# PSUM banks chosen by the planner, a new order of the first loads, and late output tiles placed among the up-projection pairs

### Which function is being tuned?

```python
def reference(x, norm_mix_pre, w_in, ..., w_down, norm_ffn_post):
    h = rmsnorm(x, norm_mix_pre[l])
    proj = h @ w_in[l]                                # [q | k | v | u], 512 each
    q, k = rope(q), rope(k)
    y_attn = moba_attention(q, k, v)
    y_pool = pool_mixer(u, w_pool[l], b_pool[l], pool_scale[l])
    mix = jnp.concatenate([y_attn, y_pool], axis=-1) @ w_out[l]
    x = x + rmsnorm(mix, norm_mix_post[l])
    h = rmsnorm(x, norm_ffn_pre[l])
    f = conv_ffn(h, w_up[l], conv_w[l], conv_b[l], w_down[l])
    return x + rmsnorm(f, norm_ffn_post[l])
```

### What does the change do?

1. A PSUM bank (or pair) is no longer given by a ring or a fixed rule when an operation is recorded. A `Use` names candidate banks, and the scheduler picks the one free earliest when it places the first matmul of that use; the earlier owner's operations become dependences.
2. Weight casts, evictions of transposes and of v and u may go to ScalarE or VectorE (`either`); the scheduler takes whichever is free. Its cost model of transfers gets other rates.
3. The identity and the triangle come as the first transfer of ScalarE's queue, in f32, and are cast by VectorE; before, GpSimd's queue loaded and converted them. The column gain moves to SyncE's queue behind the second x tile.
4. All eight weight pieces are asked for ahead of x tiles 4 to 7 and the second rope table, which now wait until the readers of the fourth staging buffer's first content are done. The pool constants wait for a weight too.
5. v and u of group 0 are recorded ahead of the norms of group 1, in two halves of 256 columns, one for each weight piece.
6. Output tiles 12 to 15 are recorded among the up pairs, behind pairs 2, 4, 6 and 8, instead of ahead of all. The up weights get six buffers instead of four, and the down weights are loaded five pairs later.

The core of the diff:

```diff
+class Use:
+    def __init__(self, cands):
+        self.cands = cands
+        self.ids = None
+        self.ops = []
+        self.left = 0
+        self.b = [Buf(excl=True) for _ in cands[0]]
...
+    def either(self, fns, n, kinds=None, **kw):
+        o = self.op("act", None, n=n, **kw)
+        o["alts"] = {e: (fns[e],) + self.cost(e, n, (kinds or {}).get(e)) for e in fns}
+        return o
...
+            if any(u.ids is None for u in o["uses"]):
+                u = [u for u in o["uses"] if u.ids is None][0]
+                assert e == "pe"
+                free = [(max(freed.get(i, 0.0) for i in c), c) for c in u.cands
+                        if all(i not in owner or owner[i].left == 0 for i in c)]
+                if not free:
+                    blocked.append(o)
+                    continue
+                f, c = min(free)
+                if f > t + 1e-9:
+                    heapq.heappush(wait[e], (f, o["prio"], o["idx"], o))
+                    continue
+                u.ids = c
...
-        dma("act", "c0", [(gcol, gcol_d)], wr=[buf("gcol")], nbytes=4096)
-        dma("act", "c1", [(mk, mk_d), (colp, colp_d), (hm, hm_d)], wr=[buf("c1")], nbytes=60000)
-        dma("pool", "cst", [(cst, idtri_d)], wr=[buf("cst")], nbytes=131072, cast=True)
+        cstf = f32v(aT8, 256)
+        dma("act", "cst", [(cstf, idtri_d.rearrange("p a n -> p (a n)"))], wr=[buf("top8")], nbytes=131072)
+        op("dve", lambda e: e.tensor_copy(out=MEM[:, aCS:aCS + 128].bitcast(BF16), in_=cstf), rd=[buf("top8")], wr=[buf("cst")],
+           n=256)
...
         for tt in range(4):
             first_x(tt)
+            if tt == 1:
+                dma("sp", "c0", [(gcol, gcol_d)], wr=[buf("gcol")], nbytes=4096)
         load_w(0)
         dma("sp", "rp0", [(rpt[0], rope_d[0])], wr=[buf("rp0")])
         for n in range(1, 4):
             load_w(n)
-        for tt in range(4, 8):
-            first_x(tt)
-        dma("sp", "rp1", [(rpt[1], rope_d[1])], wr=[buf("rp1")])
-        dma("pool", "c2", [(poolA, poolA_d), (wpool, w_pool_d.rearrange("g i o -> i g o"))], wr=[buf("poolc")],
-            nbytes=1048576, cast=True)
...
         for n in range(4):
             cast_w(n)
             load_w(n + 4)
-        bulk.append(buf("ws3").w[-1])
+        for tt in range(4, 8):
+            first_x(tt, buf("ws3").pw)
+        bulk.append(xsrc[7][1].w[-1])
+        dma("sp", "rp1", [(rpt[1], rope_d[1])], wr=[buf("rp1")], deps=buf("ws3").pw)
+        dma("sp", "c1", [(mk, mk_d), (colp, colp_d), (hm, hm_d)], wr=[buf("c1")], nbytes=60000)
         qk_all(0)
-        norms(1)
+        dma("pool", "c2", [(poolA, poolA_d), (wpool, w_pool_d.rearrange("g i o -> i g o"))], wr=[buf("poolc")],
+            deps=list(buf("ws3").w), nbytes=1048576, cast=True)
         for n in range(4, 8):
             cast_w(n)
+        rest[0] = HI4
+        vu(0, 0)
+        vu(0, 1)
+        rest[0] = ALL8
+        norms(1)
+        rest[0] = HI4
...
-        ring = Ring([4, 5, 6, 7])
         qk_all(1)
-        vu(0, 0)
-        vu(0, 1)
...
-        for tt in range(8, 16):
+        for tt in range(8, 12):
             sec1(tt)
         sc.base = P_FFN
-        for n in range(4):
+        for n in range(6):
             load_wu(n)
...
+        def late(p):
+            if p in (2, 4, 6, 8):
+                sec1(11 + p // 2)
+
+        up_section(0, rp_al, alias_g, late)
```

More of the change, by code:

```diff
@@ L50, in all @@
         return self.r + self.w
+class Use:
[5 more added lines that the diff above has]
+        self.b = [Buf(excl=True) for _ in cands[0]]
+        for b in self.b:
+            b.use = self
 class Sched:
@@ L58 @@
            ("pool", "pool"): 0.148}
-    RATE = 300000.0
-    CAST = 230000.0
+    RATE = 320000.0
+    CAST = 215000.0
     def __init__(self, nc, st):
@@ L79, in _collect @@
             if eng == "pe":
-                ds += [h for h in b.w if h["eng"] == "pe"]
+                ds += [h for h in b.w if "pe" in h["alts"]]
         return ds
@@ L93, in _add @@
             b.w.append(o)
+        o["uses"] = []
+        for b in list(rd) + list(wr) + list(wp):
+            if b.use is not None and b.use not in o["uses"]:
+                o["uses"].append(b.use)
+                b.use.ops.append(o)
         return o
@@ L132, in dma @@
             self.dsem[key] = [self.st.enter_context(self.nc.semaphore("d_" + key)), 0]
-        o = dict(kind="dma", key=key, sig=False, seq=0, eng=queue, ndma=len(pairs), nbytes=nbytes, cast=cast,
-                 fn=lambda e: [e.dma_start(out=o_, in_=i_) for (o_, i_) in pairs],
-                 cost=(0.62 if queue == "pool" else 0.45) * len(pairs))
+        fn = lambda e: [e.dma_start(out=o_, in_=i_) for (o_, i_) in pairs]
+        o = dict(kind="dma", key=key, sig=False, seq=0, ndma=len(pairs), nbytes=nbytes, cast=cast,
+                 alts={queue: (fn, (0.62 if queue == "pool" else 0.45) * len(pairs), 0.0)})
         return self._add(o, raw, rd, wr, wp, prio)
     def schedule(self):
-        ops = [o for s in self.streams.values() for o in s]
+        ops = self.ops
         users = {id(o): [] for o in ops}
@@ L146, in schedule @@
             remaining[id(o)] = len(o["raw"])
-            ready[id(o)] = 0.0
+            ready[id(o)] = {e: 0.0 for e in o["alts"]}
         wait = {e: [] for e in self.streams}
@@ L151, in schedule @@
             if remaining[id(o)] == 0:
-                heapq.heappush(wait[o["eng"]], (0.0, o["prio"], o["idx"], o))
+                for e in o["alts"]:
+                    heapq.heappush(wait[e], (0.0, o["prio"], o["idx"], o))
         free_at = {e: 0.9 for e in self.streams}
@@ L156, in schedule @@
         self.est = 0.0
-        for _ in range(len(ops)):
+        owner = {}
+        freed = {}
+        blocked = []
+        for o in ops:
+            for u in o["uses"]:
+                u.left = len(u.ops)
+        done = 0
+        while done < len(ops):
             best = None
             for e in self.streams:
+                while avail[e] and "t0" in avail[e][0][2]:
+                    heapq.heappop(avail[e])
+                while wait[e] and "t0" in wait[e][0][3]:
+                    heapq.heappop(wait[e])
                 if avail[e]:
@@ L173, in schedule @@
             o = heapq.heappop(avail[e])[2]
+            if "t0" in o:
+                continue
[10 more added lines that the diff above has]
+                    heapq.heappush(wait[e], (f, o["prio"], o["idx"], o))
+                    continue
+                u.ids = c
+                seen = {id(d) for d in o["raw"]}
+                for i in c:
+                    if i in owner:
+                        o["raw"] += [d for d in owner[i].ops if id(d) not in seen]
+                        seen |= {id(d) for d in owner[i].ops}
+                    owner[i] = u
+            done += 1
+            o["eng"] = e
+            o["fn"], o["cost"], o["dur"] = o["alts"][e]
             free_at[e] = t + o["cost"]
             if o["kind"] == "dma":
-                line[e] = max(line[e], t + 1.2) + o["nbytes"] / (self.CAST if o["cast"] else self.RATE)
-                fin = max(line[e], free_at[e] + 0.8) + 0.8
+                busy = any(line[q] > t + 1.5 for q in line if q != e)
+                rate = self.CAST if o["cast"] else self.RATE
+                if busy and o["nbytes"] < 200000:
+                    line[e] = max(line[e], t + 1.2) + o["nbytes"] / rate
+                    fin = max(line[e], free_at[e]) + 7.5
+                else:
+                    line[e] = max(line[e], t + 1.2) + o["nbytes"] / (rate * (0.6 if busy else 1.0))
+                    fin = max(line[e], free_at[e] + 0.8) + 0.8
             else:
@@ L182, in schedule @@
             out[e].append(o)
-            for u in users[id(o)]:
[L184 to L190, removed]
+            for u in o["uses"]:
+                u.left -= 1
+                if e != "pe":
+                    for i in u.ids:
+                        freed[i] = max(freed.get(i, 0.0), fin + self.LAT[(e, "pe")])
+                if u.left == 0:
+                    for w in blocked:
+                        heapq.heappush(wait["pe"], (t, w["prio"], w["idx"], w))
+                    blocked = []
+            for u in users[id(o)]:
+                rdy = ready[id(u)]
+                for ue in rdy:
+                    if o["kind"] == "dma":
+                        lat = 0.15
+                    elif ue == e == "pe":
+                        lat = -o["dur"]
+                    else:
+                        lat = self.LAT.get((e, ue), 0.12)
+                    rdy[ue] = max(rdy[ue], fin + lat)
                 remaining[id(u)] -= 1
                 if remaining[id(u)] == 0:
-                    heapq.heappush(wait[u["eng"]], (ready[id(u)], u["prio"], u["idx"], u))
+                    for ue in rdy:
+                        heapq.heappush(wait[ue], (rdy[ue], u["prio"], u["idx"], u))
         self.streams = out
@@ L318, in build @@
```

(88 more changed lines are left out.)

192 lines of the change are left out of this document (94 added, 98 removed).

### What does the profiler show before the change?

How to read it: one execution, slowest core, us unless ns; L and a number is a source line. 1 busy time by engine, 2 the same in 40 slices (tenths; PEclk the granted TensorE clock), 3 DMA queues, 4 the chain that set the end, 5 groups by cost and what they waited for, 6 DMA issues and landing times.

```text
span 876.4 us, 13388 instructions; the slowest of 8 cores (869.3 to 876.4 us)
## 1 busy us (share of the span) xinstructions
PE 803.7 (92%) x4084; PEld 373.9 (43%) x4084; DVE 522.0 (60%) x727; ACT 416.7 (48%) x680; POOL 288.3 (33%) x312
## 2 busy tenths in 40 slices
PE   1748999998999899998799999999999999999995
PEld 1323554444444444443344444444444444444442
DVE  3668657835743555465678777722367777773222
ACT  3342687456777788853435444411134455451111
POOL 2445001402300354565636445411014444432100
PEclk9959998998999999999999999999999999999998
DMA  8977003101073333368567777513255445501221
GB/s 234 321 189 194 19 1 97 37 16 54 32 117 96 89 130 121 122 155 209 140 121 120 113 118 116 88 73 120 97 137 80 73 73 74 81 15 47 98 83 61
DMA packets 31429, 91.18 MB, mean 104 GB/s; under 512 B 4480, under 2 KB 10368, under 8 KB 30336
## 3 DMA queue, kind: packets, MB, share of 16 engines
q0 software_dynamic: 13360, 32.84, 24.3%
q1 hardware_dynamic: 17424, 57.38, 19.7%
q10 hardware_dynamic: 576, 0.11, 0.1%
HBM read 100.99 MB, written 16.78 MB: 134 GB/s over the span
## 4 chain that ended last, share of the span: by engine, by line
PE 79%; DVE 7%; DMA 6%; issue 4%; POOL 2%; ACT 1%; SPq 0%; DVEq 0%; POOLq 0%; ACTq 0%
PE ps L728 33%; PE ps L778 17%; PE ps L647 6%; PE ps L629 6%; PE ps L682 4%; PE ps L582 4%; PE ps L498 4%; DMA MEM<-w_vu 3%; DMA MEM<-w_qk 2%; PE ps L485 1%; DVE MEM L699 1%; DMA MEM<-w_up_r 1%; PE ps L634 1%; POOL MEM L450 1%; DVE MEM L479 1%
## 5 line engine op out<-in xcount | busy, mean ns | idle before, releaser
L728 PE MATMUL ps<-MEM 128*128 128x512 bf16 x1408 | 308.7, 380 | 4.8 <-DVE MEM L745 4.2
L728 PEld LDWEIGHTS ps<-MEM 128*128 128x128 bf16 x1408 | 137.6, 98 | 171.4 <-issue 9.5
L644 ACT ACTIVATE MEM<-ps 128x512 bf16<-128x512 f32 (+1 forms) x320 | 159.7, 535 | 78.7 <-PE ps L634 32.4
L735 ACT ACTIVATE MEM<-ps,MEM 128x1024 f32<-128x1024 f32 x88 | 105.8, 1204 | 155.4 <-PE ps L728 155.1
L778 PE MATMUL ps<-MEM 128*128 128x512 bf16 x704 | 152.3, 379 | 0.0
L760 POOL TENSOR_TENSOR MEM<-MEM 128x1024 bf16<-128x1024 f32 x44 | 103.6, 2355 | 128.6 <-DVE MEM L748 78.5
L738 DVE SCALAR_TENSOR_TENSOR MEM<-ps,MEM 128x1023 f32<-128x1023 f32 x88 | 112.6, 1282 | 44.0 <-ACT MEM L735 44.0
L629 PE MATMUL ps<-MEM 72*128 72x512 bf16 (+2 forms) x320 | 112.2, 358 | 11.0 <-DVE MEM L479 9.5
L741 DVE SCALAR_TENSOR_TENSOR MEM<-ps,MEM 128x1022 f32<-128x1022 f32 x88 | 112.5, 1281 | 8.7
L647 PE MATMUL ps<-MEM 128*128 128x512 bf16 (+2 forms) x320 | 111.7, 354 | 3.0 <-ACT MEM L644 1.6
L778 PEld LDWEIGHTS ps<-MEM 128*128 128x128 bf16 x704 | 68.8, 98 | 83.2 <-issue 0.3
(11 more groups left out here) (76 smaller groups left out, 706.1 us busy)
## 6 DMA issues: line engine op xcount, KB each, us to landing
MEM<-w_up_r POOLq DMA_DIRECT2D x44, 512.0 KB, 6.2
MEM<-x SPq DMA_DIRECT2D x32, 512.0 KB, 4.4
x1s<-MEM SPq DMA_DIRECT2D x16, 512.0 KB, 3.0
MEM<-x1s SPq DMA_DIRECT2D x16, 512.0 KB, 3.4
out<-MEM SPq DMA_DIRECT2D x16, 512.0 KB, 2.6
MEM<-w_down POOLq DMA_DIRECT2D x22, 256.0 KB, 6.9
MEM<-w_qk SPq DMA_DIRECT2D x4, 1024.0 KB, 22.3
MEM<-w_vu SPq DMA_DIRECT2D x4, 1024.0 KB, 24.1
```

Of the source, the lines that this page charges most:

```text
L644: op("act", lambda e, c0=c0, b=b, p=p: e.activation(out=PT[p][:, c0:512], in_=bk[b][:, c0:512], func=AF.Exp, scale=SCALE), rd=[bank[b]], w ...
L728: op("pe", lambda e, c=c, half=half, pr=pr, ws=ws, tb=tb: e.matmul(bk[2 * pr + tb], lhsT=wu[ws][:, c, half * 128:(half + 1) * 128], rhs=HY ...
L735: op("act", lambda e, pr=pr, ch=ch, ts=ts: e.activation(out=tA[ts], in_=PS[pr][:, :], func=AF.Identity, scale=cwb[:, ch, 2:3], bias=cwb[:, ...
```

### What were the times without the change?

| | before |
|---|---|
| time, median of 3 runs | 878.17 us (875.68 to 879.35) |
| profiled execution, its own time | 877.98 us |
| span of its slowest core, core 0 | 876.4 us (cores 869.3 to 876.4) |
| TensorE busy | 803.7 us (92%) |
| VectorE busy | 522.0 us (60%) |
| ScalarE busy | 416.7 us (48%) |
| GpSimd busy | 288.3 us (33%) |
| mean granted TensorE clock, core 0 | 0.973 of full |
| moved by the DMA queues | 91.18 MB |

### What happened to the run time?

The kernel now needs 2.9% less time.

| | before | after |
|---|---|---|
| time, median | 878.53 us | 853.09 us |
| ratio after to before | | 0.9708 (0.9676 to 0.9741) |
| span of the slowest core | 876.4 us | 851.7 us (core 1) |
| TensorE busy / idle in that span | 803.7 / 72.7 us | 794.2 / 57.5 us |
| mean granted clock, that core | 0.973 | 0.989 |

The medians count every execution of a kernel; a few ran in a slower state (one of the four after, 945 us, with a lower clock on one die), without which no median given here moves by more than about 1 us, and the ratios leave those out.

What follows compares the result with a forecast made beforehand. Where the change acts, the prediction took the kernel to be bound by a chain of transfers, not TensorE. From 878 us it took 20 off, 14 at the start and 6 for late tiles: 858 us, range 846 to 870.

Steps and rivals of the forecast that it cites:

- The start: First 66 us: of 35 us of holes and 5 of half clock, 23 remain; a gain of 17, 14 counted.
- the k weight near 13 us instead of 19.9: Kernel start: four x tiles and one weight, 3.1 MB at 322 GB/s, land the first k weight near 13 us.
- The v and u weights: First 66 us: about 3 MB fewer ahead bring the last weights near 38 us instead of 47.7, filling TensorE's waits.
- The late tiles: Before the up section, TensorE idles 10.1 us of 44; late output tiles among up pairs take 6 us off.
- the eviction of transposes: Before the up section: 4.2 us of TensorE's 10.1 us idle put down to this, 5.3 to normalised rows.
- The planned banks: No one place named: banks planned by the scheduler take small waits away; nothing counted.
- The identity: Kernel start: its earlier transfer is worth little by itself, since the k weight comes later.
- The way to the other side: Late x tiles 4 to 7 open a 15 us hole at half clock, up pairs slow: 884 us; slower 0.06.

### Why was the prediction right in the whole and wrong in several terms?

The prediction said 858 us, 20 us less than before: 14 from the start of the kernel, 6 from the late output tiles, nothing from the banks. The time was 853.1 us, 25.4 less and inside the range of 846 to 870. The main cause of the gain is the order of the first transfers, weights ahead of the second x group. In the trace about 14 of the 25 us are won in the first 66 us. With the old order back (and with it v and u of group 0 late and in one piece, as before) the kernel took 882.8 us, the gain gone and 4.7 us more; with the engines of the casts and evictions put back besides, 875.4 us.

That the sum came so near was in part luck. Idle time and lowered clock of the slowest cores, taken window by window, give some 14 us won up to 66 us, 2 lost again up to 132, 9 won from there to 220 us, and 2 more up to 484. The prediction had the first of these right and priced 6 us at a place that gave nothing; the 9 us between 132 and 220 us, for which it had no term, stood in their stead.

**The start, right in kind and in sum, wrong in its parts.** The prediction read 35 us of holes and 5 us of half clock out of the first 66 us, expected 23 to remain (11 before the first k product, 6 from the weights' pace, 6 around the second x group), and counted 14 of the 17. Measured: the idle time there fell from 35.2 to 24.5 us, 10.7 less, and between 44 and 66 us the mean granted clock rose from 0.54 to 0.92. Taking these means for the busy time, a clock of 0.54 over 11.2 us of work cost 5.2 us, one of 0.92 over 18.3 us costs 1.5; with these 3.7 us the start gave about 14. But the 24.5 us that remain are 17.4 in the first 22 us, where 11 were expected ahead of the first k product, and 7.1 behind, where 12 were expected: two misses that nearly cancel.

**The step that failed at the start is the k weight near 13 us instead of 19.9.** It was asked for at 4.2 us and landed 12.7 us later, near 17. The sum divided 3.1 MB by the 322 GB/s of the second stretch; the first stretch moved 234 before and 260 after, and with 234 it would have come to 16. Nor could the first k weight gain from passing the second x group: before, too, it was asked for ahead of it (2.9 against 7.6 us). And after the change it is no longer what the first k product waits for: that product starts at 21.4 instead of 24.0 us, 4.5 us behind the weight's landing, at the end of a chain from an x tile that lands at 12.9 us through its norm, its transposes and their eviction.

**The v and u weights gained more than counted.** The last weights were to land near 38 us instead of 47.7. But 47.7 us was the landing of the first of the four v and u weights: the last, asked for at 36.7 us, landed 23.3 us later, at 60. After the change the last is asked for at 35.7 us and lands 6.9 us later, near 43. The transfers won some 17 us, not 10. It is the transfers, and not the early place of v and u in the record: with that place undone alone the kernel took 850.9 us.

**The late tiles, wrong.** The step that failed is "with the late tiles among up pairs I count 6 us off". With the late tiles undone alone the kernel took 853.4 us against 853.1. The hole of 10.1 us between 396 and 440 us did close to 0.6, which taken alone looks like the forecast come true. But 3.1 us opened between 440 and 484 us and 2.9 more between 308 and 396 us; with the late tiles undone the same three stretches idle 11.8 us instead of 10.5. A hole closed in one window was taken for time won. The hole had also been misread. Of the two waits that the prediction put it down to, normalised rows (5.3 us) and "the eviction of transposes" (4.2 us), the first was a total over 130 to 445 us, of which 2.7 us lie in the hole; and the second is no eviction of transposes but up products that wait for VectorE's last read of a PSUM bank pair. So more of that hole was a wait for banks than for normalised rows. Moving the late tiles does not remove such waits by itself: with the late tiles moved but banks fixed by the old rules, up products still wait 4.7 us in all for that read. Nor does the bank planner alone: with banks planned but the late tiles ahead of all pairs, no up product waits so, but transposes of output tiles wait 4.7 us for the same read. The late tiles did save 4.9 us where banks were fixed while recording by a poorer rule (887.2 us without them, 882.3 with).

**The planned banks, wrong.** The step "nothing counted" missed 6.5 us. With only the banks put back to the fixed rules of before, 859.6 us were measured. The early start of the up pairs that planned banks allow (345.2 us, against 358.4 with fixed banks) is worth at most about half of it: held back until attention was over, the kernel took 856.2 us. Another part is seen between 132 and 220 us: 84.1 us busy with 507 products at full clock, against 81.5 with 477 at 0.98 under fixed banks. That is some 4 of the 9 us that this stretch gave. The load order is not behind these 9 us: with the old order the stretch runs full too (85.3 us busy at full clock).

**The identity, not tested alone.** It was called worth little, since the k weight comes later. The first transposes started at 12.1 us instead of 11.6. They no longer wait for the identity but for the norm of the first x tile, which itself landed later: ScalarE waited for it until 7.5 us instead of 4.9. The time of the first transposes agrees with "little"; the reason given does not hold after the change, since the k weight is there before the transposes are done.

**The way to the other side did not come.** It had a hole of 15 us at half clock around the late second x group; TensorE idles 3.8 us between 44 and 66 us, at 0.92. The up pairs were not slowed either: once the last late tile is through, TensorE is busy 175.9 of 176 us from 484 to 660 us.

**What stays open.** The parts do not add up: the load order together with the engines 22 us, banks 6.5, late tiles 0.3, v and u's place none, are 29 and not 25. The old load order under the new planner starts worse than in the kernel before: the v and u weights are asked for until 51.7 us instead of 36.7 (54.5 with the old engines), since the casts that free their staging buffers end later: the fourth weight's on VectorE at 51.6 us instead of 36.6. So undoing the order takes away more than it had given: by 132 us it has lost some 22 us against the changed kernel, and some 10 against the kernel before. Which part of the change makes that start worse, beside the free choice of engine (7 us there), was not tried; the new transfer rates in the scheduler's cost model, never undone, are one candidate. Nor was it tried which transfer matters most (the order of weights and x, the masks, or the pool constants moved out of the way), or what the two further up buffers are worth. About 5 of the 9 us between 132 and 220 us, most of it the clock (0.92 before, 0.98 to 1.00 in the runs with old order or old banks), have no shown cause. And a single late transfer is on the chain after: the block indicators of the first attention group, asked for between 44 and 45 us, landed at 58.2 and held its first product until 58.3 us.

### What carries over to other kernels?

When an engine idles in the first tens of microseconds, look for what stands ahead of the awaited transfer on its queue: here 1 MB landed 7.6 us after its request instead of 24.1, with no byte less moved, and the first 66 us gave about 14 of the 25 us. Take the rate of the stretch in which the transfer runs: 322 GB/s, read from a later stretch, put a landing at 13 us that came at 17. Look up which code line a wait names, and over which stretch it was summed, before a term is built on it: a wait for a PSUM bank was read here as one for the eviction of transposes, and the banks were priced at nothing. A hole that closes in one window is a gain only if the windows around it did not open: add the idle time of the whole stage, or better compare when the next stage starts. And a rule for PSUM banks in recorded order can chain work that is otherwise free: one choice of bank for the transposes of output tiles cost 22.7 us.

### What did the runs show of the hardware that was not expected?

The granted clock of TensorE fell to its lower level of the two (1.2 of 2.4 GHz) behind quite short holes: in windows of 8 us of the kernel before (TensorE busy, clock, DMA share, GB/s) it read

```profile
136.00:144.00 8.00, 6.18 (x37) 0.71 0.32 101
144.00:152.00 8.00, 8.00 (x41) 0.86 0.51 161
200.00:208.00 8.00, 6.59 (x34) 0.57 0.41 131
```

where TensorE had idled 1.8 us in the first and 1.4 us in the last; the longest single holes just ahead of the two falls were 1.1 and 1.6 us. These dips make the mean clock 0.92 between 132 and 220 us, a stretch in which TensorE is 92% busy. The length of a hole did not decide alone: in the changed kernel TensorE idled 2.0 us in such a window, with a longest hole of 1.1 us, and kept its full clock:

```profile
88.00:96.00 8.00, 5.96 (x28) 1.00 0.06 9
```

Small transfers were no faster than large ones asked for at about the same time. After the change 64 KB of block indicators on GpSimd's queue took 11.1 to 18.2 us to land, 512 KB x tiles on SyncE's queue, asked for between 36 and 39 us, 8.7 to 16.3 us.
